# Memory keys made at the start, modulation slabs in places of their own, keys and normed memory kept in DRAM

**Profile.** The page is one execution under the profiler, slowest core; times in us unless marked ns, Lnnn a source line. Parts: engine busy times, 40 slices in busy tenths (PEclk is TensorE's granted clock), DMA queues, the critical chain, the costliest instruction groups (busy, mean ns, idle before and its releaser), DMA issues.

```text
span 1290.1 us, 21180 instructions
## 1 busy us (share of the span) xinstructions
PE 1180.9 (92%) x8372; PEld 997.0 (77%) x8372; DVE 467.7 (36%) x833; ACT 593.4 (46%) x869; POOL 905.7 (70%) x913
## 2 busy tenths in 40 slices
PE   2998999999898999998999888989889999999997
PEld 2898987776677888787978867777669877888785
DVE  6476436744443111004246565331333133111101
ACT  2464133236435454435444346644465444544533
POOL 0688434434495888885999985679779756888784
PEclk9999799999999999999999999999899999999999
DMA  9656223333454666554655443436546534666562
GB/s 334 195 146 172 62 67 101 114 99 99 161 166 148 182 192 180 179 182 113 184 145 147 134 145 100 147 104 191 174 135 183 162 98 147 182 185 187 164 197 97
DMA packets 182915, 196.76 MB, mean 153 GB/s; under 512 B 7416, under 2 KB 141856, under 8 KB 182688
## 3 DMA queue, kind: packets, MB, share of 16 engines
q1 hardware_dynamic: 178336, 186.62, 48.2%
q10 hardware_dynamic: 4480, 8.78, 2.1%
HBM read 194.31 MB, written 1.06 MB: 151 GB/s over the span
## 4 chain that ended last, share of the span: by engine, by line
PE 72%; POOL 9%; DVE 8%; issue 5%; ACT 5%; DMA 2%; POOLq 0%; ACTq 0%; SPq 0%; DVEq 0%
PE ps L633 20%; PE ps L635 19%; PE ps L634 19%; PE ps L630 11%; POOL wlo L2493 9%; PE ps L638 3%; DMA raw<-in_ada_w 1%; ACT whi L1225 1%; DVE hE L1746 1%; DVE gt L1746 1%; ACT L1225 1%; DVE x L1754 1%; DVE acc L1754 0%; DVE gab L1746 0%; ACT gt L1225 0%
## 5 line engine op out<-in xcount | busy, mean ns | idle before, releaser
L2493 POOL TENSOR_TENSOR wlo<-raw,whi 128x256 fp32r<-128x256 f32 (+1 forms) x904 | 900.2, 1028 | 369.2 <-ACT whi L1225 365.4
L1225 ACT ACTIVATE whi<-raw 128x1024 fp32r<-128x1024 f32 x325 | 341.4, 1056 | 317.6 <-PE ps L635 296.8
L633 PE MATMUL ps<-whi,hThi 128*128 128x512 f32 (+2 forms) x672 | 269.4, 401 | 10.8 <-POOL wlo L2493 5.2
L635 PE MATMUL ps<-whi,hTlo 128*128 128x512 f32 (+2 forms) x672 | 260.6, 388 | 0.0
L634 PE MATMUL ps<-wlo,hThi 128*128 128x512 f32 (+2 forms) x672 | 260.0, 387 | 0.0
L633 PE MATMUL ps<-hThi,whi 128*128 128x256 f32 x576 | 171.1, 297 | 11.5 <-issue 4.6
L634 PE MATMUL ps<-hTlo,whi 128*128 128x256 f32 x576 | 164.7, 286 | 0.0
L635 PE MATMUL ps<-hThi,wlo 128*128 128x256 f32 x576 | 164.5, 286 | 0.0
L633 PEld LDWEIGHTS ps<-whi,hThi 128*128 128x128 f32 x672 | 128.1, 191 | 40.5 <-issue 13.3
L635 PEld LDWEIGHTS ps<-whi,hTlo 128*128 128x128 f32 x672 | 128.3, 191 | 26.7
L634 PEld LDWEIGHTS ps<-wlo,hThi 128*128 128x128 f32 x672 | 128.5, 191 | 21.9
(11 more groups left out here) (364 smaller groups left out, 1542.1 us busy)
## 6 DMA issues: line engine op xcount, KB each, us to landing
raw<-in_w_in SPq DMA_DIRECT2D x121, 512.0 KB, 3.6
raw<-in_ffn_w_in SPq DMA_DIRECT2D x176, 256.0 KB, 3.1
raw<-in_ffn_w_down SPq DMA_DIRECT2D x44, 512.0 KB, 3.6
raw<-in_ada_w SPq DMA_DIRECT2D x24, 512.0 KB, 5.3
raw<-in_w_mkv SPq DMA_DIRECT2D x16, 512.0 KB, 3.7
raw<-in_w_o SPq DMA_DIRECT2D x8, 512.0 KB, 3.6
raw<-in_w_branch_a SPq DMA_DIRECT2D x8, 512.0 KB, 3.7
raw<-in_w_branch_b SPq DMA_DIRECT2D x8, 512.0 KB, 3.7
```

Of the source, the lines that this page charges most:

```text
L633: e.matmul(o, l[0], r[0], start=start, stop=False)
L635: return e.matmul(o, l[1], r[0], start=False, stop=stop)
L1225: return e.activation(o, i, f, **k)
L2493: p = e.tensor_tensor(wlo[c % NHL][:, o], raw[i % NRAW][:, o], whi[c % NHL][:, o], ALU.subtract)
```

**Timings so far.**

| what | value |
|---|---|
| time, median of 3 runs | 1288.52 us (1287.28 to 1294.29) |
| the profiled execution's own time | 1291.93 us |
| its span | 1290.1 us |
| TensorE matmul busy | 1180.9 us (92%) |
| GpSimd busy | 905.7 us (70%) |
| ScalarE busy | 593.4 us (46%) |
| VectorE busy | 467.7 us (36%) |
| DRAM read | 194.31 MB, 151 GB/s over the span |
| chain that ended last | TensorE 72%, GpSimd 9%, VectorE 8% |

**Task.**

```python
def first_block(x, c, ada_w, ada_b, norm_g, w_in, ...):
    mod = silu(c) @ ada_w + ada_b                 # ada_w: 1024 x 3072
    shift, scale, gate = split(mod, 3)
    h = rms_norm(x, norm_g) * (1 + scale) + shift
    p = h @ w_in                                  # the first projection
    ...

def second_block(x, mem, ...):
    ...                                           # ffn1, two mixing branches
    x = x + rmsnorm(y @ w_out, mix_post_g)
    h = rmsnorm(x, mem_pre_g)
    mem_n = rmsnorm(mem, mem_kv_g)                # mem: 256 x 1024
    q = h @ w_mq
    k, v = split(mem_n @ w_mkv, 2)                # w_mkv: 1024 x 2048
    o = softmax(q @ k.T / 16) @ v                 # 4 heads of 256
    x = x + rmsnorm(o @ w_mo, mem_post_g)
    ...                                           # ffn2
```

**Modification.** The normed memory is made first of all, in the buffer `gtm`, and turned into `mT`. The eight key slabs are multiplied ahead of the first projection: five between the modulation slabs, three after them. Keys go to `qabs`, from there to a DRAM scratch, and come back to `kb` late; the normed memory's two parts go to DRAM scratches and come back to `oa`. Each of the sixteen modulation slabs has a place of its own in buffers that are not used yet, and all are issued without a wait. The last four of them are multiplied on TensorE by `cs` in place of VectorE. Late in the second block the chain `memnorm` and the units `mk` are gone; `mv0` stands beside `mixend`, and `mv1` alone beside the memory softmax.

```diff
-        for n in range(4):
-            for kh in range(4):
-                self.slab([(None, ada[...])], (2, 512), True)
-                do("ada", 4 * n + kh)
-            if n % 2 == 1:
-                do("mod", n // 2)
-            if n == 2:
-                do("xnorm")
-        do("busy", 12, "main")
+        def key(c):
+            w = rows["w_mkv_2"][:, 128 * c:128 * c + 128]
+            self.unit("fm", self.slab([(None, w.rearrange("(k p) n -> p k n", p=P))], (8, 128)), f"mk{c // 2}", "key",
+                      c // 2 * 2, "m", 0, j=c % 2, last=c % 2 == 1, ahead=2 if c < 4 else 3)
+        do("busy", 30, "main")
+        for step in [0, 12, "keynorm", 1, 2, "key", 3, 4, 13, "key", "sum", 5, 6, "key", 7, 8, 14, "key", "store", "sum", "xnorm", 9,
+                     10, 15, "key", 11, "sum"]:
...
+        do("mod")
         do("hfirst")
+        for c in range(5, 8):
+            key(c)
         do("load", "small")
...
-        do("start", "memnorm")
+        do("load", "memx")
         for n in range(2):
             tm(f"wout{n}", rows["w_out_2"], [(512 * n, 512)], "post", ("mix", n, "gt"), gen=4)
...
-        do("finish", "memnorm")
         do("start", "mixend")
-        for j in range(4):
-            fm(f"mk{j}", rows["w_mkv_2"], 256 * j, 256, "copy", ("kb", 2 * j), "oa", 2)
+        tm("mv0", rows["w_mkv_2"], [(1024, 512)], "tmcopy", ("vb", 0), "oa", 2)
+        do("busy", 10)
         do("finish", "mixend")
...
         do("start", "memlog")
-        for n in range(2):
-            tm(f"mv{n}", rows["w_mkv_2"], [(1024 + 512 * n, 512)], "tmcopy", ("vb", n), "oa", 2)
+        tm("mv1", rows["w_mkv_2"], [(1536, 512)], "tmcopy", ("vb", 1), "oa", 2)
         do("open", "memlog", 10)
@@ SyncE
+            for step in [0, "key", 1, 12, 2, "key", 3, 4, 13, "key", 5, 6, 7, "key", 14, 8, "x", 9, 10, 15, 11]:
+                if step == "key":
+                    slab_in(early)
+                    early += 1
+                elif step == "x":
+                    e.dma_start(x[:, :, :], ...)
+                else:
+                    n, kh = divmod(step, 4)
+                    e.dma_start(ada_in[step], ada[...]).then_inc(S["ada", step].tick("in", by=16), 16)
@@ TensorE
+            def mod_part(kh):
+                w.wait_ge(S["ada"], "cs")
+                w.wait_ge(S["ada", 12 + kh], "in")
...
+                for k in range(2):
+                    kk = 2 * kh + k
+                    for q in range(4):
+                        for p0 in (0, 64):
+                            m = mm(PS[7][p0:p0 + 64, 12 + q:13 + q], ada_in[12 + kh][:, k, q * 128 + p0:q * 128 + p0 + 64],
+                                   cs[:, kk:kk + 1], False, False)
@@ ScalarE's queue
+            def m_store():
+                w.wait_ge(S["lhs"], ("m", 0, 7, 1))
+                for z, d in zip(mT, m_dram):
+                    e.dma_start(d, z[...]).then_inc(S["m_out"].tick("out", by=16), 16)
+            def key_store():
+                w.wait_ge(S["ev_v"], ("mk3",))
+                e.dma_start(key_dram, qabs[...]).then_inc(S["k_out"].tick("out", by=16), 16)
+            def memx_load():
+                w.wait_ge(S["m_out"], "out")
+                for s, key in free_h("oa", 1):
+                    w.wait_ge(S[s], key)
+                for z, d in zip(oa, m_dram):
+                    e.dma_start(z[...], d).then_inc(S["mem_x"].tick("x", by=16), 16)
```

More of the change, by code:

```diff
@@ L28 @@
 CON = {}
-for _n, _w in [("ident", 128), ("flip", 128), ("strict", 128), ("incl", 128), ("zero", 128), ("causal", 128),
-               ("ones64", 128), ("four", 1), ("off", 7 * 128), ("pair", 5 * 64), ("eye", 64), ("low", 5 * 16), ("eye32", 32), ("reset", 256), ("one", 256),
-               ("eps", 4), ("hot", 384)]:
+for _n, _w in [("ident", 128), ("eps", 4), ("flip", 128), ("strict", 128), ("incl", 128), ("zero", 128), ("causal", 128),
+               ("ones64", 128), ("four", 1), ("off", 64), ("pair", 5 * 64), ("eye", 64), ("low", 5 * 16), ("eye32", 32), ("reset", 256), ("one", 256),
+               ("hot", 384)]:
     CON[_n] = (sum(w for _, w in CON.values()), _w)
@@ L34 @@
 NC = CON["hot"][0]
+NA = CON["flip"][0]
 def constants():
@@ L49, in constants @@
     put("ones64", s // 64 == t // 64)
-    put("off", np.concatenate([(s // (2 << l) == t // (2 << l)) & ((s >> l) % 2 == 0) & ((t >> l) % 2 == 1)
-                               for l in range(7)], axis=1))
     col = np.arange(64)[None, :]
+    put("off", (s % 64 // 2 == col // 2) & (s % 2 == 0) & (col % 2 == 1))
     put("pair", np.concatenate([(s % 64 // (2 << l) == col // (2 << l)) & ((s >> l) % 2 == 1) & ((col >> l) % 2 == 0)
@@ L114, with __init__ @@
 class Unit:
-    def __init__(self, kind, slab, grp, ev, arg, lhs="h", gen=0, kh=0, nk=8, j=0, w=2, last=True, keep=False):
+    def __init__(self, kind, slab, grp, ev, arg, lhs="h", gen=0, kh=0, nk=8, j=0, w=2, last=True, keep=False,
+                 ahead=NHL):
         self.kind, self.slab, self.grp, self.ev, self.arg = kind, slab, grp, ev, arg
         self.lhs, self.gen, self.kh, self.nk, self.j, self.w = lhs, gen, kh, nk, j, w
-        self.last, self.keep = last, keep
+        self.last, self.keep, self.ahead = last, keep, ahead
 FREED = {"shift": "ev_v", "copy": "ev_v", "scaled": "ev_a", "silu": "ev_v", "f": "ev_a", "ckv": "ev_v", "ki": "ev_v",
          "wi": "ev_v", "gate1": "ev_a", "gate": "ev_a", "pa": "ev_v", "pb": "ev_v", "wo": "ev_v", "tmcopy": "ev_v",
-         "gt2": "ev_v", "ga": "ev_v", "post": "ev_a", "ffn": "ev_v", "fb": "ev_a"}
+         "gt2": "ev_v", "ga": "ev_v", "post": "ev_a", "ffn": "ev_v", "fb": "ev_a",
+         "key": "ev_v"}
 HEAD = ([(.9, 1.6, 0), (.9, 2.8, 0), (.5, .5, 0)] + [(.5, .5, 0), (1., .6, 0)] * 6
@@ L219, in build @@
         fm, tm, do, ada = self.fm, self.tm, self.do, rows["ada_w"]
-        for n in range(4):
-            for kh in range(4):
-                self.slab([(None, ada[256 * kh:256 * kh + 256, 512 * n:512 * n + 512].rearrange("(k p) n -> p k n", p=P))],
-                          (2, 512), True)
-                do("ada", 4 * n + kh)
-            if n % 2 == 1:
-                do("mod", n // 2)
-            if n == 2:
-                do("xnorm")
-        do("busy", 12, "main")
+        def key(c):
[6 more added lines that the diff above has]
+            if step == "key":
+                key(sum(u[0] == "unit" for u in self.todo))
+            elif step == "sum":
+                do("sum", sum(u[0] == "sum" for u in self.todo))
+            elif step == "store":
+                do("load", "m_store")
+            elif step in ("keynorm", "xnorm"):
+                do(step)
+            else:
+                do("ada", step)
+        do("mod")
         do("hfirst")
+        for c in range(5, 8):
+            key(c)
         do("load", "small")
@@ L234, in build @@
             fm(g, w, c0, n, "shift", f0)
+            if g == "k0":
+                do("load", "key_store")
         do("start", "bias")
@@ L424, in lay_out @@
         return order
-SIGNALS = ["vecs", "const", "small", "bias_out", "hk", "row", "final", "mem", "out", "hi", "lo", "mm", "ev_v", "ev_a", "lhs",
+SIGNALS = ["vecs", "const", "small", "bias_out", "hk", "row", "final", "mem0", "mem1", "mem_k", "mem_x", "k_out", "m_out", "con", "out", "hi", "lo", "mm", "ev_v", "ev_a", "lhs",
            "ada", "pre_pe", "pre_v", "pre_a", "split_a", "post_v", "post_a", "turn_pe",
@@ L439, in program @@
             S["raw", i] = Signal(ctx.enter_context(nc.semaphore(f"s_raw{i}")))
+        for i in range(16):
+            S["ada", i] = Signal(ctx.enter_context(nc.semaphore(f"s_ada{i}")))
         plan = Plan(I)
@@ L481, in program @@
         cs, ones1, omu = B1("cs", [P, 8]), B1("ones1", [P, 1]), B1("omu", [P, 13])
+        zero16 = B1("zero16", [P, 16])
         dsa_bufs = ([dz0, rl[:, :, :, :].rearrange("p a b k -> p (a b) k")],
@@ L487, in program @@
         mod, hsc = M1("mod", [P, 16]), M1("hsc", [P, 8])
-        xn0, tmp0, acc = M1("xn0", [P, 2, 1024]), M1("tmp0", [P, 8, 256]), M1("acc", [P, 4, 512])
+        mT = [M1("mThi", [P, 8, 256], F32R), M1("mTlo", [P, 8, 256], F32R)]
+        xn0, tmp0, acc = M1("xn0", [P, 2, 1024]), M1("tmp0", [P, 8, 256]), M1("acc", [P, 3, 512])
+        more = M1("more", [P, 5, 1024])
+        ada_in = [za[:, :, :], zb[:, :, :], qq[:, 0:4, :], qq[:, 4:8, :], hk[0][:, :, :], hk[1][:, 0:4, :], hk[1][:, 4:8, :]]
+        ada_in = [z.rearrange("p a b -> p (a b)") for z in ada_in]
+        ada_in += [more[:, i, :] for i in range(5)] + [row[:, :], rl[:, :, :, :].rearrange("p a b n -> p (a b n)")]
+        ada_in += [tmp0[:, 4 * i:4 * i + 4, :].rearrange("p a b -> p (a b)") for i in range(2)]
+        ada_in = [z.rearrange("p (k n) -> p k n", k=2) for z in ada_in]
         m1s.close()
@@ L541, in program @@
         bias_dram = nc.dram_tensor("bias_scratch", (8, 384), F32, kind="Internal").ap()
-        LHS = {("h", g): hT for g in range(7)} | {("ya", 0): ya, ("yb", 0): yb} | {("oa", g): oa for g in range(4)}
```

(148 more changed lines are left out.)

13 lines of the change are left out of this document (5 added, 8 removed).

**After the run.** About level: a run takes 0.42% less time than it did.

The changed kernel took 1285.66 us (median of 20 runs, 1279.79 to 1290.28) against 1289.38 us for the kernel before; the ratio is 0.9958, interval [0.9945, 0.997]. The medians differ by 3.7 us and the ratio makes it 5.4, where 15 had been forecast. The profiled execution has a span of 1286.9 us, 3.2 us under that of before.

What follows compares the result with a forecast made beforehand. Transfers bound the kernel ahead of the first projection, TensorE from there on; moving work from late stage to start gives -28 + 3 + 6 + 4 = -15 us, so 1274 us, range 1263 to 1284.

Steps and rivals of the forecast that it cites:

- the start becomes only 4 us longer: Start: five key slabs fit TensorE's empty time, three more run while h is evicted; 4 us added to the total.
- room for five key slabs: First 43 us: TensorE's 19 us are largely filler, so five key slabs (14 us) go there while the transfers set the pace.
- the end of the modulation at 40 to 46 us: Start: 12.5 MB at 313 GB/s take 40 us; TensorE's key slabs, small matmuls, transposes and fillers take 40 to 46 in order.
- The three slabs under the making of `h`: Before the first projection: three further key slabs, 8.5 us, run while h is evicted.
- Small matmuls: Start, TensorE: 64 more small matmuls take 14 us at 0.22 each, or half if narrow loads are cheaper.
- -28 us for keys and memory norm: Late stage: eight key slabs leaving save 22.6 us; the memory norm, its transposes and part of TensorE's idle time, 5 us.
- the two chains that lose cover: Late stage: the chain ending the mix adds 3 us; the memory softmax, with one value half as cover, adds 6.
- the strongest way to a slower kernel: Start as one serial chain ending 20 us later, both late chains open by 8 us each: about 1296 us; slower 0.05.

**Why the prediction was wrong.**

**Main cause.** Eight slabs of memory keys were moved from the late stage, where they cost their TensorE time, to the start, where they cost about the same. With the keys left out and the rest of the change kept, the load of `w_pa`, a later weight, comes at 309.5 us; with them it comes at 331.2, 21.7 us later. Up to that load the keys added 22.1 us to TensorE's busy time and took 0.4 us from its idle time. The late stage became 22.4 us shorter. What is left of the gain, 3.2 us in the profiled pair and 3.7 between the medians, is about what the rest of the change gives without the keys by the load of `w_pa`: 309.5 against 312.4 us in the kernel before.

**The step that failed: the start becomes only 4 us longer.** It became 18.7 us longer at the load of `w_pa`. The prediction took TensorE's empty time in the first 43 us as room for five key slabs, and let three more run while `h`, the first projection's input, is made.

- *Room that does not exist yet.* The first key product started at 20.0 us. With four slabs ahead of the modulation instead of five, and the norm of `x` moved ahead of the fifth slab's rounding, the modulation was ready at 48.2 us and the projection started at 60.7; with all eight behind it, at 38.8 and 66.2. So in that better order four early slabs held the modulation back by 9.4 us and bought 5.5 us. In the order of the change five early slabs held it back to 54.7 us, the projection started at 67.7, and they bought nothing. The times of these three kernels are not told apart (ratios to the kernel before 0.9933, 0.9947 and 0.9958, with overlapping intervals); the marks, read from one profiled execution of each, are.
- *Engines in order.* The prediction summed busy times and transfers and put the end of the modulation at 40 to 46 us; it came at 54.7. The transfers did what it said: the last modulation slab, issued at 27.8, landed 11.5 us later, at 39.3. But ScalarE stood 10.9 us at the fifth key slab while `x`, landed at 33.8, waited behind it. With the norm of `x` put ahead, ScalarE began it 8.5 us sooner and then waited 6.1 us for VectorE, which had modulation products and then a copy of finished keys before it; the modulation was ready only 2.0 us earlier, and the load of `w_pa` came no earlier. Only when the fifth slab was also multiplied behind the modulation's sum did that load come earlier, by 5.6 us.
- *The three slabs under the making of `h`.* They were counted at 8.5 us. They ran from 54.3 to 67.7, 13.5 us: 3.1 us of that are a wait for GpSimd's remainder of the last slab, whose rounding stood behind `h` on ScalarE, and that slab then took 4.4 us at a granted clock of 0.62, where a slab takes 2.8 at full clock.
- *Small matmuls.* The 64 were bounded at 7 to 14 us and took 4.6, in four groups of 1.10 to 1.29. The trace has 128 records of them, two for each matmul, so the row that gave the price, 16 in 3.54 us, was 8 matmuls. That error went the other way and does not explain the loss.

**The late stage: the sign right, and somewhat too small.** The prediction had -28 us for keys and memory norm, and +3 and +6 for the two chains that lose cover (the one that ends the mix, and the memory softmax), -19 in all; measured are -22.4 from the load of `w_out` on. TensorE's idle time there did not grow but fell, from 13.7 to 11.5 us. How the 22.4 divide between the terms is not shown: if the 28 are right, the two chains cost some 6 us together and not 9. The mark itself moves: counted from the load of `w_pa`, the changed kernel gained 23.6 us up to the second feed-forward layer, and four kernels with other starts and the same late stage 23.1 to 25.8.

**The rival that came closest** was the strongest way to a slower kernel: a start that turns into one serial chain of transfers, key evictions and small matmuls, and two open chains late. It had the size of the start right (20 us; measured 18.7), in part by luck, as the transfers were done at 39.3 us and the small matmuls took 4.6; its 8 us of open chains on each side late did not come, so the kernel still ended ahead.

**What stays open.** The 2.6 MB of early key slabs were not taken away by themselves with the products kept, so how much of TensorE's idle time is held open by their transfers, and how much by their rounding and remainders, is not shown. The runs show only that the same bytes in a better order save 5.6 us at the load of `w_pa`.

**What to carry to other kernels.**

Idle time of an engine at the start is not room by itself: ask when the moved work's own inputs are ready, and what in each engine's order will stand behind it until then. A sum of busy times and bytes gives the earliest end; to get the likely end, walk every engine's list and look for the entry that waits for a late transfer while ready work stands behind. To learn whether overlap is real, put the moved work in one block where it overlaps nothing, and leave it out once: here, at the load of `w_pa`, the first cost nothing (330.1 us against 331.2) and the second gained 21.7 us.

**What the runs showed of the hardware.**

GpSimd's remainders were slower beside VectorE's modulation sums: the median piece of 128x256 up to 64 us took 906 ns, against 736 ns before, with the longest at 1296 against 951, and VectorE's sums in turn took up to 1257 ns, against 753 at most before. With all keys multiplied behind the modulation, where the remainders start at 35.0 us, the median piece took 731 ns. The first line is the changed kernel, the second the kernel before (ns min/median/max).

```profile
L2580 POOL TENSOR_TENSOR wlo<-raw,whi x33: 718/906/1296, 13.5 to 63.1; 128x256 fp32r<-128x256 f32 x33
```

```profile
L2493 POOL TENSOR_TENSOR wlo<-raw,whi x28: 719/736/951, 37.6 to 63.9; 128x256 fp32r<-128x256 f32 x28
```

The Trainium skill's page "SBUF — State Buffer", section "SBUF: two separate sides", states that VectorE operations with two SBUF inputs and GpSimd operations take turns at one shared port pair, and that the loser waits for the whole instruction. The trace agrees in direction, on both engines; the median of GpSimd's pieces grew by 170 ns.

With twenty-odd transfers issued without a wait, the DMA engines moved 377 to 399 GB/s in each 8 us window between 8 and 32 us. The Trainium skill's page "DMA: Bandwidth & Descriptors", section "Specifications", names 435 GB/s as the ceiling of the SBUF side and about 358 for the HBM side of one core; the measured rate lies between the two, so the lower one was not a limit here.

The granted clock fell to 0.50, the lower level of 1.2 GHz, for the second key slab, after TensorE had been busy for 0.34 us in the 3.38 us before: the wait for a remainder was paid twice, once as idle time and once as 2.5 us of slower products.
